# A bank wait at each channel's first matmul, and a weight unit returned at its own last one

## What was changed

Taking a bank and waiting for it become two steps. In the groups after the first (`gi > 0`) PE waits for a channel's banks just ahead of that channel's first matmul. A weight unit is marked used at the signal of its own last matmul: per channel in those groups, and per projection (`wide`, `up_pair`) in the convolution and the up-projection. GpSimd's `INVC` rows are signalled one by one.

```diff
             def bank(use, n=1):
                 p, had = bk.take(use, n)
+                clear(had)
+                return p
+
+            def clear(had):
+
                 for u in had:
                     on.wait_ge(*done["free", u])
-                return p
...
-            def wide(use, S, unit, ready, halo=0, pause=None):
+            def wide(use, S, unit, ready, halo=0, pause=None, end=False):
...
+                if end:
+                    sig.same(("used", unit))
...
-                        wide(("cg", j, S), S, UNIT[t, "cg", j], ready, halo=2)
-                        wide(("hv", j, S), S, UNIT[t, "hv", j], ready, halo=2)
+                        end = si == len(ss) - 1
+                        wide(("cg", j, S), S, UNIT[t, "cg", j], ready, halo=2, end=end)
+                        wide(("hv", j, S), S, UNIT[t, "hv", j], ready, halo=2, end=end)
...
-                    for a in ("cg", "hv", "bg"):
-                        sig.same(("used", UNIT[t, a, j]))
...
                         for S in SUBS[t]:
-                            ps = [bank(("dn", pi, oc, S), len(S)) for oc in ocs]
+                            ps = [bk.take(("dn", pi, oc, S), len(S)) for oc in ocs]
                             if gi == 0:
+                                for _, had in ps:
+                                    clear(had)
...
                             else:
-                                for u, p, oc in zip(unit, ps, ocs):
+                                for u, (p, had), oc in zip(unit, ps, ocs):
+                                    clear(had)
                                     on.wait_ge(*done["w", u])
...
+                                    if S == SUBS[t][-1]:
+                                        sig.same(("used", u))
-                        for u in unit:
-                            sig.same(("used", u))
+                        if gi == 0:
+                            for u in unit:
+                                sig.same(("used", u))
...
-                    on.wait_ge(*done["invc"])
+                    on.wait_ge(*done["invc", g])
```

More of the change, by code:

```diff
@@ L613, in project, with up_pair @@
                         at[oc]()
-            def up_pair(t, j, S, pause=None, steps=False):
+            def up_pair(t, j, S, end, pause=None, steps=False):
                 def ready(b):
@@ L628, in up_pair @@
                         sig.same(use)
+                        if end:
+                            sig.same(("used", unit))
                     else:
-                        wide(use, S, unit, ready, halo=2, pause=pause if q == 0 else None)
+                        wide(use, S, unit, ready, halo=2, pause=pause if q == 0 else None, end=end)
                     if q == 0 and pause is not None:
@@ L676, in tensor_program @@
                     for si, S in enumerate(ss):
-                        wide(("cg", j, S), S, UNIT[t, "cg", j], ready, halo=2)
-                        wide(("hv", j, S), S, UNIT[t, "hv", j], ready, halo=2)
+                        end = si == len(ss) - 1
+                        wide(("cg", j, S), S, UNIT[t, "cg", j], ready, halo=2, end=end)
+                        wide(("hv", j, S), S, UNIT[t, "hv", j], ready, halo=2, end=end)
                         for S_, g in PMS[t].get((j, si), ()):
                             pool_rows(S_, g)
-                        wide(("bg", j, S), S, UNIT[t, "bg", j], ready)
+                        wide(("bg", j, S), S, UNIT[t, "bg", j], ready, end=end)
                         if j == 3 and t == 1:
                             bk.rest[bk.of["bg", j, S]] = 8
-                    for a in ("cg", "hv", "bg"):
-                        sig.same(("used", UNIT[t, a, j]))
                 before = None
@@ L706, in tensor_program @@
                     for i, (j, S) in enumerate(seq):
+                        end = all(j_ != j for j_, _ in seq[i + 1:])
                         if pi == 0 and i == 0:
-                            up_pair(t, j, S, pause=lambda: squares(2, blks[-1]))
+                            up_pair(t, j, S, end, pause=lambda: squares(2, blks[-1]))
                         else:
[L710 to L713, removed]
+                            up_pair(t, j, S, end, steps=pi == 0 and S == (4,) and j == 0)
                     if pi == 2:
@@ L726, in tensor_program @@
                                         on.wait_ge(*done["gm", j0 + k, s_])
-                                    for u, p in zip(unit, ps):
+                                    for u, (p, _) in zip(unit, ps):
                                         for bi, b in enumerate(S):
@@ L1313, in gpsimd_program @@
                 for c in range(wdw - 1):
-                    e.memset(INVC[:, g, c:c + 1], 1.0 / (c + 1)).then_inc(*sig.out("invc"))
+                    e.memset(INVC[:, g, c:c + 1], 1.0 / (c + 1)).then_inc(*sig.out(("invc", g)))
             on.wait_ge(*done["x", 2, 4])
```

## The computation

```python
h = rmsnorm(r, g_mix)
proj = h @ w_in                                   # (N, T, 2048): u | bg | cg | hv
y_pool, pool_new = pool_mix(u, pool_prev, pos, w_pool, pool_scale)
conv_y, conv_new = causal_dwconv(cg * hv, conv_prev, conv_w, conv_b)
r = r + jnp.concatenate([y_pool, bg * conv_y], axis=-1) @ w_out
h2 = rmsnorm(r, g_ffn)
up, ffn_new = causal_dwconv(h2 @ w_up, ffn_prev, ffn_conv_w, ffn_conv_b)   # 2 * 2816 columns
a, v = jnp.split(up, 2, axis=-1)
r = r + (jax.nn.silu(a) * v) @ w_down
gate = jax.nn.sigmoid(rmsnorm(r, g_ple) @ w_ple_gate)
r = r + gate * (p @ w_ple_proj)
y = rmsnorm(r, g_final)
```

## The kernel as it stood

| | |
|---|---|
| median of 3 executions | 851.97 us (835.59 to 852.49) |
| profiled execution | 835.59 us, span 834.0 us |
| cores, span | 833.4 to 834.0 us |
| PE matmul busy | 795.5 us (95%) |
| VectorE / ScalarE / GpSimd busy | 67% / 42% / 37% |
| chain that ended last | PE 86%, DVE 6%, issue 3%, ACT 3%, DMA 1% |
| DMA | 129.29 MB, mean 155 GB/s |

### One profiled run, no edit

The page is one execution under the profiler, slowest core; times in us unless marked ns, Lnnn a source line. Parts: engine busy times, 40 slices in busy tenths (PEclk is TensorE's granted clock), DMA queues, the critical chain, the costliest instruction groups (busy, mean ns, idle before and its releaser), DMA issues.

```text
span 834.0 us, 12673 instructions; the slowest of 8 cores (833.4 to 834.0 us)
## 1 busy us (share of the span) xinstructions
PE 795.5 (95%) x4140; PEld 772.6 (93%) x4140; DVE 556.8 (67%) x821; ACT 353.2 (42%) x580; POOL 306.1 (37%) x397
## 2 busy tenths in 40 slices
PE   4899999999999999999999999999998998999994
PEld 3699999999999999999999998999998998999984
DVE  3577746877645764677664767785986776577465
ACT  2523334555204451455446555225552142345463
POOL 2110124254412451244433673224353154255442
PEclk9999999999999999999999999999999999999998
DMA  9744253364363336333346127784476957456534
GB/s 258 240 123 147 77 165 105 98 173 130 121 215 100 78 76 185 96 124 102 127 127 188 57 79 216 239 252 136 128 227 195 281 168 198 155 178 196 170 105 164
DMA packets 36063, 129.29 MB, mean 155 GB/s; under 512 B 4224, under 2 KB 6912, under 8 KB 35232
## 3 DMA queue, kind: packets, MB, share of 16 engines
q0 software_dynamic: 30928, 107.38, 43.8%
q1 hardware_dynamic: 5072, 21.10, 7.5%
HBM read 119.44 MB, written 9.88 MB: 155 GB/s over the span
## 4 chain that ended last, share of the span: by engine, by line
PE 86%; DVE 6%; issue 3%; ACT 3%; DMA 1%; POOL 0%; DVEq 0%; SPq 0%; ACTq 0%; POOLq 0%
PE PS L568 49%; PE PS L739 9%; PE PS L593 6%; PE PS L777 6%; PE PS L604 5%; PE PS L729 4%; PE PS L656 3%; DVE H L1026 3%; PE PS L552 2%; PE PS L794 1%; DVE R L1090 1%; DMA R<-xT 1%; DVE SCR L1142 1%; ACT PS L848 1%; PE PS L580 0%
## 5 line engine op out<-in xcount | busy, mean ns | idle before, releaser
L568 PE MATMUL PS<-H,WS 128*128 128x418 f32 (+3 forms) x2232 | 426.2, 351 | 3.2 <-DVE H L1026 1.5
L568 PEld LDWEIGHTS PS<-H,WS 128*128 128x128 f32 x2232 | 416.9, 188 | 9.5 <-issue 4.6
L1142 DVE SCALAR_TENSOR_TENSOR SCR<-PS,VEC,SCR 128x832 f32<-128x832 f32 (+3 forms) x288 | 247.1, 872 | 74.9 <-ACT SCR L898 58.9
L1276 POOL DMA_DIRECT2D WS<-wst x204 | 111.8, 553 | 203.0 <-PE PS L568 53.8
L1354 POOL TENSOR_TENSOR GB<-SCR 128x832 fp32r<-128x832 f32 (+3 forms) x72 | 112.2, 1558 | 200.9 <-DVE SCR L1142 126.0
L898 ACT ACTIVATE SCR<-PS,VEC 128x832 f32<-128x832 f32 (+3 forms) x144 | 125.4, 875 | 115.3 <-PE PS L568 115.2
L1090 DVE TENSOR_TENSOR R<-PS,R 128x416 f32<-128x416 f32 (+3 forms) x128 | 84.2, 689 | 71.0 <-PE PS L739 33.4
L1026 DVE SCALAR_TENSOR_TENSOR H<-R,VEC,PS 128x416 fp32r<-128x416 f32 (+1 forms) x104 | 61.4, 637 | 44.9 <-ACT PS L858 44.9
L739 PE MATMUL PS<-GB,WS 128*128 128x416 f32 (+1 forms) x392 | 74.8, 350 | 2.8 <-DVE R L1090 2.8
L739 PEld LDWEIGHTS PS<-GB,WS 128*128 128x128 f32 x392 | 72.9, 188 | 4.2 <-issue 3.8
L842 ACT ACTIVATE H<-R 128x416 fp32r<-128x416 f32 (+1 forms) x98 | 50.5, 548 | 60.8 <-DVE R L1090 54.6
(11 more groups left out here) (86 smaller groups left out, 541.5 us busy)
## 6 DMA issues: line engine op xcount, KB each, us to landing
WS<-wst POOLq DMA_DIRECT2D x188, 512.0 KB, 5.8
yT<-R SPq DMA_DIRECT2D x4, 1664.0 KB, 8.3
WS<-wst POOLq DMA_DIRECT2D x16, 384.0 KB, 4.6
R<-xT SPq DMA_DIRECT2D x2, 1664.0 KB, 11.7
R<-xT SPq DMA_DIRECT2D x6, 416.0 KB, 7.8
R<-xT SPq DMA_DIRECT2D x3, 832.0 KB, 12.0
GB<-pT POOLq DMA_DIRECT2D x5, 416.0 KB, 4.4
SCR<-xT SPq DMA_DIRECT2D x1, 1664.0 KB, 14.0
```

Of the source, the lines that this page charges most:

```text
L568: ins = e.matmul(PS[:, p + bi, 0:BN[b] + halo], lhs(k), Hb(b, k, halo), start=k == 0, stop=k == 7)
L1142: e.scalar_tensor_tensor(out=scr(use, S), in0=psv(use, S, 2 - d, n + 2 - d), scalar=vcol(FW + 44 * (2 - d) + c), in1=scr(use, S), op0=ALU. ...
L1276: e.dma_start(out=WS[:, i % NW, 0:cols], in_=wst_d[i % NUNIT, :, 0:cols]).then_inc(*slots[i % NW].out(("w", i)))
```

## Forecast, written ahead of the run

The prediction took the matmul engine as the bound, 95% busy over 834.0 us; removing two bank waits gave 835.6 - 2.8 = 832.8 us, with earlier transfers worth at most 0.5 us. It forecast 833 us, range 829 to 851 us.

## Timing with the edit

The kernel needs nearly the same time, 0.43% less.

The changed kernel takes 832.85 us in the median of 12 executions (831.92 to 850.32); the kernel before, in 14, 851.59 us (835.59 to 867.65). The ratio of the two is 0.9957, with a 95% interval of 0.9941 to 0.9973. So the change is worth 3.3 us by the medians of these, 832.37 against 835.67 us, and some 3.6 us by the ratio.

What follows compares the result with a forecast made beforehand.

## Afterwards

### What to carry to other kernels

Ask for a buffer at the instruction that first writes it: a wait for a group's buffers at once is as long as the last of them, though the first may be free, and it grows with the group. To price such a wait, compare the length of the same matmuls behind the pause and without it, and not the idle time alone; here each restart cost 0.25 us beside it. That a queue waits often for returned buffers, here 52.1 us behind one line, promised no gain in time, since the engine that uses them waited 0.5 us for what it fetches.

### What the runs showed of the hardware

A pause of PE can cost more than itself, by the clock. Behind the 1.4 us pauses of the kernel before, the granted clock stayed at 1.00 on all eight cores. With the pauses at 2.3 us, made by asking for one more pair of banks ahead of the second group, it fell to 0.50, the 1.2 GHz level, on some cores and not on others of the same execution: behind the first pause on cores 0, 1, 3, 4 and 6, behind the second on cores 3, 4 and 6. Ahead of the first pause the engine had worked without a break through the first group, 9.2 us, on all of them, and core 6, where the clock fell, and core 7, where it stayed, both paused 2.28 us there. Each fall made the following matmuls 1.5 us longer on core 6 than on core 7 (16.71 against 15.17 us, 12.94 against 11.42 us), so 0.9 us of longer pause became some 2.4 us, and the slowest of eight cores sets the time. Why the same pause lowers the clock on one core and not on the next stays open.
